# A forgetting-attention and retention block: weights in contiguous chunks, output weights cast by ScalarE, new lags in the work lists, and statistics and value copies on VectorE in the last two units of a sequence

**Profiler page.** The page is one execution under the profiler, slowest core; times in us unless marked ns, Lnnn a source line. Parts: engine busy times, 40 slices in busy tenths (PEclk is TensorE's granted clock), DMA queues, the critical chain, the costliest instruction groups (busy, mean ns, idle before and its releaser), DMA issues.

```text
span 2217.5 us, 57407 instructions; the slowest of 8 cores (2204.9 to 2217.5 us)
## 1 busy us (share of the span) xinstructions
PE 2008.8 (91%) x18752; PEld 999.2 (45%) x18752; DVE 1130.5 (51%) x2986; ACT 1496.4 (67%) x1958; POOL 595.6 (27%) x839
## 2 busy tenths in 40 slices
PE   3578898999999999999998989899999999999997
PEld 2234454545454454444443535454545445444443
DVE  2473746475554644534426564647555464453344
ACT  1133455676777878989973445567677787897995
POOL 0132414141321402302304241414132140230221
PEclk9789999999999999999999999999999999999999
DMA  8952525242332413313314252525233231320212
GB/s 189 203 136 57 126 66 125 59 121 63 90 89 58 102 41 82 89 25 84 83 27 130 78 121 61 120 60 127 62 90 89 68 92 44 83 75 16 65 43 78
DMA packets 248174, 189.24 MB, mean 85 GB/s; under 512 B 201296, under 2 KB 217936, under 8 KB 247888
## 3 DMA queue, kind: packets, MB, share of 16 engines
q1 hardware_dynamic: 241984, 164.56, 29.6%
q10 hardware_dynamic: 5904, 21.01, 4.6%
HBM read 95.34 MB, written 33.55 MB: 58 GB/s over the span
## 4 chain that ended last, share of the span: by engine, by line
PE 67%; DMA 9%; issue 8%; DVE 7%; ACT 5%; POOL 3%; DVEq 0%; SPq 0%; POOLq 0%; ACTq 0%
PE pb L653 32%; PE sc L787 12%; PE O L821 12%; PE pb L720 5%; ACT PT L944 4%; DMA VA<-w_in 3%; PE sc L798 2%; DMA xd<-x 1%; DMA RT<-rot 1%; DMA y<-xd 1%; DVE mm L1074 1%; DMA uT<-xn 1%; DMA gfox<-x 1%; DVE mixed L1173 1%; DVE mm L1072 1%
## 5 line engine op out<-in xcount | busy, mean ns | idle before, releaser
L944 ACT ACTIVATE PT<-sc,B 128x1024 bf16<-128x1024 f32 x896 | 972.9, 1114 | 221.2 <-PE O L821 114.5
L653 PE MATMUL pb<-W,uT 128*128 128x512 bf16 x3072 | 804.5, 386 | 75.9 <-DVE mm L1074 43.0
L821 PE MATMUL O<-VA,PT 128*128 128x65 bf16 x8448 | 429.5, 195 | 23.6 <-ACT PT L944 12.0
L821 PEld LDWEIGHTS O<-VA,PT 128*128 128x128 bf16 x8448 | 338.2, 98 | 222.2 <-issue 176.2
L787 PE MATMUL sc<-QS,K 64*128 64x512 bf16 (+1 forms) x1152 | 405.0, 374 | 29.5 <-ACT PT L944 25.5
L789 PE MATMUL sc<-QSW,K 64*128 64x512 bf16 (+1 forms) x1152 | 406.6, 375 | 0.0
L653 PEld LDWEIGHTS pb<-W,uT 128*128 128x128 bf16 x3072 | 257.3, 99 | 329.6 <-issue 138.0
L1197 POOL TENSOR_TENSOR rot<-mm 128x256 bf16<-128x256 f32 x128 | 93.6, 731 | 1021.4 <-DVE mm L1074 1021.4
L653 PE MATMUL pb<-WO,mixT 128*128 128x512 bf16 x1024 | 265.1, 381 | 3.9 <-DVE mm L1074 3.5
L787 PEld LDWEIGHTS sc<-QS,K 64*128 64x128 bf16 x1152 | 95.1, 93 | 370.0 <-issue 360.3
L947 ACT ACTIVATE PT<-sc 128x1024 bf16<-128x1024 f32 x128 | 131.1, 1025 | 108.3 <-PE sc L798 90.0
(11 more groups left out here) (103 smaller groups left out, 2199.4 us busy)
## 6 DMA issues: line engine op xcount, KB each, us to landing
x_s<-x SPq DMA_DIRECT2D x62, 512.0 KB, 3.7
xd<-x SPq DMA_DIRECT2D x62, 512.0 KB, 3.9
y<-xd SPq DMA_DIRECT2D x61, 512.0 KB, 2.7
VA<-w_in ACTq DMA_DIRECT2D x32, 512.0 KB, 15.6
QSW<-QS SPq DMA_DIRECT2D x128, 64.0 KB, 2.0
cst<-cossin SPq DMA_DIRECT2D x64, 96.0 KB, 2.0
VA<-w_out ACTq DMA_DIRECT2D x8, 512.0 KB, 9.6
gfox<-x SPq DMA_DIRECT2D x4, 512.0 KB, 11.5
```

Of the source, the lines that this page charges most:

```text
L653: ins = e.matmul(out, lhsT=lhsT(kc), rhs=rhs(kc), start=(kc == 0), stop=(kc == 7))
L821: ins = e.matmul(O[:, c0:c0 + 65], lhsT=PT[:, n % 2, b * 512 + t * 128:b * 512 + (t + 1) * 128], rhs=VA[:, 2 * k + b, h, :], start=(begin ...
L944: e.activation(out=PT[:, n % 2, :], in_=sc[n % 2][:, :], func=AF.Exp, scale=0.125, bias=B[:, k, h:h + 1]).then_inc(expd, 1)
```

**Timings so far.**

| | before |
|---|---|
| time, median of 3 runs | 2223.15 us (2221.38 to 2329.8) |
| time of the profiled execution | 2219.06 us |
| its span, slowest core (all: 2204.9 to 2217.5) | 2217.5 us |
| TensorE (PE) busy | 2008.8 us, 91% |
| ScalarE (ACT) busy | 1496.4 us, 67% |
| VectorE (DVE) busy | 1130.5 us, 51% |
| GpSimd (POOL) busy | 595.6 us, 27% |
| granted clock of TensorE, mean of the slowest core | 0.976 |

**Computes.**

```python
u = rms_norm(x, pre_norm_gain)                     # x (16, 4096, 1024) float32
proj = einsum('bsd,de->bse', u, w_in)              # w_in (1024, 4104)
fq, fk, fv, fz, ff, rq, rk, rv, rz = split(proj)   # 512 each, ff 8
c = cumsum(log_sigmoid(ff + fox_forget_bias))      # per head
fox = softmax(fq fk^T / 8 + c[t] - c[s], causal) @ fv      # 8 heads of 64
ret = chunkwise_retention(rotary(rq), rotary(rk), rv)      # 4 heads of 128, group norm
mixed = concat(fox * silu(fz), ret * silu(rz))
y = x + rms_norm(mixed @ w_out, post_norm_gain)    # w_out (1024, 1024)
```

**Change tried.**

`w_in` is handed over as `w_ch`, in which each chunk of 128 rows by 1,024 columns is one contiguous block; before, a chunk was 1,024 columns out of rows of 4,104. The cast of the eight `w_out` chunks (times 0.5) goes from VectorE to ScalarE, with a semaphore `casto` of its own. In units with `gi % 8 >= 6` of both sequences, the sum of squares of `x` and of the output product, which ScalarE took with its Square function, comes from VectorE's `bn_stats` and `bn_aggr`, and VectorE copies `rv` out of its bank. The model in `order` lets chunks land at 28 + 2.4 j us in place of 12 + 1.9 j, starts TensorE at 27.0 in place of 12.5, and has other lags. The small tiles of statistics become parts of one tile, and semaphores are added (not shown).

```diff
@@ -32,7 +32,7 @@
 
 
 
-LAG = {"ev": 0.1, "ea": 0.1, "qsw": 0.2, "ffa": 0.1, "lf": 2.0, "cume": 0.05, "cumv": 1.5, "fke": 0.1, "fqe": 0.1, "qsw2": 1.2, "fve": 0.1, "fzt": 0.05, "fzg": 1.8, "rke": 0.7, "rkp": 2.7, "rqe": 0.1, "rqp": 1.5, "rt": 3.0, "kdp": 2.8, "cs": 1.8, "rve": 0.65, "rzt": 0.05, "rzg": 1.2, "xt": 0.1, "xs": 4.4, "xm": 5.3, "xn": 6.5, "xl": 7.4, "x3": 14.0, "sd": 0.1, "gn1": 0.4, "gn2": 4.0, "sta": 0.7, "stc": 1.5, "osq": 0.05, "og": 1.2, "om": 1.0, "of": 2.8, "ys": 4.7, "xr": 6.21, "mt": 0.2, "ep": 0.3, "fzgate": 2.2, "ogate": 5.0}
+LAG = {"ev": 0.05, "ea": 0.1, "qsw": 0.2, "ffa": 0.1, "lf": 2.0, "cume": 0.05, "cumv": 1.5, "fke": 1.3, "fqe": 0.7, "qsw2": 1.8, "fve": 0.1, "fzt": 0.05, "fzg": 1.8, "rke": 0.7, "rkp": 2.7, "rqe": 0.1, "rqp": 1.5, "rt": 3.3, "kdp": 2.8, "cs": 1.8, "rve": 0.65, "rzt": 0.05, "rzg": 1.2, "xt": 0.1, "xs": 4.4, "xm": 5.6, "xn": 6.5, "xl": 8.6, "x3": 12.8, "sd": 0.7, "gn1": 0.4, "gn2": 4.0, "sta": 0.7, "stc": 1.5, "osq": 0.05, "og": 0.9, "om": 2.2, "of": 2.8, "ys": 4.7, "xr": 6.81, "mt": 0.2, "ep": 0.3, "fzgate": 2.2, "ogate": 5.6}
 
 
 def make_consts(seq_len):
@@ -335,7 +335,7 @@
     landed = []
     chunks = [(piece, kc) for piece in PIECES for kc in range(1 if piece == "ff" else 8)]
     for j, (piece, kc) in enumerate(chunks):
-        landed.append(12 + 1.9 * j)
+        landed.append(28 + 2.4 * j)
         arrival[piece] = landed[j]
         at(landed[j], "wc", piece, kc)
         at((0.1, 0.2, 0.3, 4.1, 5.4, 6.7)[j] if j < N_SLOT else landed[j - N_SLOT] + 1.2, "wl", piece, kc)
@@ -347,7 +347,7 @@
     at(51.5, "xn", 4)
     at(52.5, "xl", 5)
     at(53, "xr", 0)
-    clock[0] = 12.5
+    clock[0] = 27.0
     for gi in range(-1, nq + 1):
         if gi == nq:
             g0 = 4 * gi - 4
@@ -382,7 +382,7 @@
     NG = NSEQ * NT
     NQS = NT // 4
     x_d = nc.dram_tensor("x", [NTOK, D_MODEL], F32, kind="ExternalInput").ap()
-    win_d = nc.dram_tensor("w_in", [D_MODEL, D_IN], F32, kind="ExternalInput").ap()
+    wch_d = nc.dram_tensor("w_ch", [4 * D_MODEL, 1024], F32, kind="ExternalInput").ap()
     wout_d = nc.dram_tensor("w_out", [D_MODEL, D_MODEL], F32, kind="ExternalInput").ap()
     g2_d = nc.dram_tensor("g2", [1, D_MODEL], F32, kind="ExternalInput").ap()
     wff_d = nc.dram_tensor("w_ff", [128, 64], F32, kind="ExternalInput").ap()
@@ -417,6 +417,7 @@
     for piece in PIECES:
         for kc in range(1 if piece == "ff" else 8):
             CHUNK[(piece, kc)] = len(CHUNK)
+    N_IN = CHUNK[("o", 0)]
     CAST_AFTER = {}
     for (piece, kc), j in CHUNK.items():
         CAST_AFTER[piece] = j + 1
@@ -536,6 +538,13 @@
                 return xd[:, :]
             return gfox[:, 2 * (g - 2):2 * (g - 1), :].rearrange("p a b -> p (a b)")
 
+        def cast(e, j):
+
+            if j < N_IN:
+                e.wait_ge(castd, j + 1)
+            else:
+                e.wait_ge(casto, j - N_IN + 1)
+
         def xd_of(g):
 
             if g < NG - 4 or g == NG - 1:
@@ -562,6 +571,16 @@
         def on_act(gi):
 
             return gi % NQS <= 3
+
+        def late(gi):
+
+            return 0 <= gi < NG // 4 and gi % NQS >= 6
+
+        def late_x(g):
+            return g >= 5 and late((g - 5) // 4)
+
+        def late_o(g):
+            return late(g // 4 + 1)
 
         def col(t):
             return (t % 2) * 16 + (t // 2) * 8
@@ -737,7 +756,7 @@
                 elif s[0] == "o":
                     g, half, j = s[1], s[2], s[3]
                     if g == 0 and j == 0 and half == 0:
-                        e.wait_ge(castd, CAST_AFTER["o"])
+                        cast(e, len(CHUNK) - 1)
                     if j == 0 and half == 0:
                         e.wait_ge(d_mt[g % 2], 16 * (g // 2 + 1))
                     proj("o", (g, half), j, bank("o", g, half)[:, :], lambda kc: mixT[:, g % 2, kc, :],
@@ -831,14 +850,19 @@
                     kc = s[2]
                     j = CHUNK[(piece, kc)]
                     if j >= N_SLOT:
-                        e.wait_ge(castd, j - N_SLOT + 1)
+                        cast(e, j - N_SLOT)
                     if piece == "ff":
                         e.dma_start(out=slot(j, 64), in_=wff_d[:, :]).then_inc(c_w[j % N_SLOT], 16)
                     elif piece == "o":
                         e.dma_start(out=slot(j), in_=wout_d[kc * 128:(kc + 1) * 128, :]).then_inc(c_w[j % N_SLOT], 16)
                     else:
-                        e.dma_start(out=slot(j), in_=win_d[kc * 128:(kc + 1) * 128, SRC[piece]:SRC[piece] + 1024]
-                                    ).then_inc(c_w[j % N_SLOT], 16)
+                        r0 = (j - 1) * 128
+                        e.dma_start(out=slot(j), in_=wch_d[r0:r0 + 128, :]).then_inc(c_w[j % N_SLOT], 16)
+                elif s[0] == "wc" and s[1] == "o":
+                    kc = s[2]
+                    j = CHUNK[("o", kc)]
+                    e.wait_ge(c_w[j % N_SLOT], 16 * (j // N_SLOT + 1))
+                    e.activation(out=WO[:, kc, :], in_=slot(j), func=AF.Copy, scale=0.5).then_inc(casto, 1)
                 elif s[0] == "xe" and s[1] % 2 == 0:
                     g = s[1]
                     e.wait_ge(xpd, g + 1)
@@ -850,7 +874,7 @@
                     full(e, "o", g - 2, 1)
                     e.activation(out=mixT[:, g % 2, 0:4, :].rearrange("p a b -> p (a b)"), in_=sc[g % 2][:, 0:512],
                                  func=AF.Copy).then_inc(d_mt[g % 2], 8)
-                elif s[0] == "xs":
+                elif s[0] == "xs" and not late_x(s[1]):
                     g = s[1]
                     if g < 4:
                         e.wait_ge(d_x0[g], 16)
@@ -876,7 +900,8 @@
                     p = bank("cum", gi)
                     full(e, "cum", gi)
                     if gi == 2:
-                        e.wait_ge(castd, len(CHUNK))
+                        cast(e, N_IN - 1)
+                        cast(e, len(CHUNK) - 1)
                     if q == 0 and gi > 0:
                         e.wait_ge(pvd, FIRST[(gi - 1, 7)] + 2)
                     if gi > 1:
@@ -915,13 +940,13 @@
                             e.wait_ge(gnd, g)
                         e.activation(out=gret[:, :, :].rearrange("p a b -> p (a b)"), in_=bank("rz", g)[:, :],
                                      func=AF.Tanh, scale=0.5).then_inc(thrd, 1)
-                elif s[0] == "rve":
+                elif s[0] == "rve" and not late(s[1] // 4):
                     g = s[1]
                     full(e, "rv", g)
                     if g > 0:
                         full(e, "rkv", g - 1)
                     e.activation(out=rv[:, :], in_=bank("rv", g)[:, :], func=AF.Copy).then_inc(pb_free[USE[("rv", g)] % 3], 1)
-                elif s[0] == "osq":
+                elif s[0] == "osq" and not late_o(s[1]):
                     g, half = s[1], s[2]
                     full(e, "o", g, half)
                     if g > 1:
@@ -952,7 +977,7 @@
         def _(e):
             e.memset(nones[:, :], -1.0).then_inc(set_n, 1)
             for s in ORDER:
-                if s[0] == "wc":
+                if s[0] == "wc" and s[1] != "o":
                     piece = s[1]
                     if piece == "ff":
                         e.wait_ge(c_pack, 16)
@@ -962,9 +987,6 @@
                     if piece == "ff":
                         e.tensor_tensor(out=W[:, :, FF:FF + 8], in0=slot(j, 64).rearrange("p (a b) -> p a b", a=8),
                                         in1=ap(pack, 140, 156, [1, 8], [0, 8]), op=ALU.mult).then_inc(castd, 1)
-                    elif piece == "o":
-                        e.tensor_scalar(out=WO[:, kc, :], in0=slot(j), scalar1=0.5, scalar2=None,
-                                        op0=ALU.mult).then_inc(castd, 1)
                     else:
                         c0 = PIECE_DST[piece]
                         if piece == "fqk":
@@ -983,6 +1005,46 @@
                     full(e, "o", g - 2, 1)
                     e.tensor_copy(out=mixT[:, g % 2, 4:8, :].rearrange("p a b -> p (a b)"), in_=sc[g % 2][:, 512:1024]
                                   ).then_inc(d_mt[g % 2], 8)
+                elif s[0] == "xs" and late_x(s[1]):
+                    g = s[1]
+                    k = g % 2
+                    n = sum(late_x(m) for m in range(g))
+                    e.wait_ge(d_x, 16 * (g - 3))
+                    e.wait_ge(rsxd, g - 1)
+                    if n > 0:
+                        e.wait_ge(axd, n)
+                    for half in range(2):
+                        e.bn_stats(out=bnx[:, half, :], in_=x[:, half * 512:(half + 1) * 512]).then_inc(bxd, 1)
+                    e.wait_ge(bxd, 2 * (n + 1))
+                    if n > 0:
+                        e.wait_ge(sqx, g)
+                    e.wait_ge(d_u[(g - 1) % 4], 16 * ((g - 1) // 4 + 1))
+                    e.bn_aggr(out=mvx, in_=bnx[:, :, :]).then_inc(axd, 1)
+                    e.wait_ge(axd, n + 1)
```

(44 more changed lines are left out.)

**Predicted.** The prediction took TensorE to bound the kernel, busy 2008.8 of 2217.5 us. From 2223 us it took 18 for chunks, 3 for output casts and 3 for late units, lists 0: 2199 us, range 2183 to 2217.

**Outcome.** Run time went down by 2.6%.

The kernel after takes 2164.76 us (median of 4 runs, the lowest 2163.64), against 2223.04 us for the kernel before on the same chip. The ratio is 0.9739 with a 95% interval of 0.9716 to 0.9761, so the change saves about 58 us, or 2.6%.

What follows compares the result with a forecast made beforehand.

Steps and rivals of the forecast that it cites:

- The step on the pace of the chunks: Weight loading at the start: contiguous w_in chunks come near w_out's speed, 2.0 us each, so 22 us for 32 chunks.
- The step from the pace to the gain: Start, 40 to 120 us: TensorE has 35 us idle to give, part of it stays; 18 us counted as gain.
- The step on the lists: New order of the engines' instruction lists: taken as 0, with 5 us to either side.
- The step on the output casts: Start, 120 to 170 us: eight casts of 0.68 us leave busy VectorE for ScalarE, 3 us at most.
- the step on the late units: Late units of both sequences: moving some 24 us of ScalarE's work per sequence returns 1 or 2 us each, about 3 us.
- The rival: Queues ordered for chunks 2.4 us apart hold evictions and exponentials back, transfers stay slow: 2232 us; no separate chance given.

**Why the prediction missed.**

The forecast was 2199 us, a gain of 24 us with a range of 2183 to 2217 us. The kernel took 2164.8 us, a gain of 58 us. The direction was right, and the chance given to a gain over 2% was far too small.

**The main cause** of the measured outcome is that a chunk of `w_in` whose rows lie end to end lands in 8.6 us in place of 15.6 us; with full transfer engines most slices moved 147 to 182 GB/s before, and 235 to 354 GB/s in the kernel after. With the contiguous chunks alone, and all else as in the kernel before, the time fell by 32 us (2187.9 and 2189.9 us, ratio 0.9854), and TensorE's waits for weight casts fell from 41.6 to 14.6 us. With `w_in` put back into its rows in the changed kernel, about 30 us came back (2191.1 to 2196.4 us). **The second cause** is the new table of lags: added to the contiguous chunks it brought 22 us more, to 2166.2 us, with nothing else of the change in the kernel.

*The step on the pace of the chunks named the right mechanism, and its number came out in part by luck.* It put the chunks at 2.0 us each. In the kernel after the 32 casts run from 25.8 to 86.4 us, which is 60.6 / 31 = 1.95 us. But with contiguous chunks and the old lists they run from 25.4 to 79.1 us, 1.73 us each, and with the new lags but the old landing times from 25.7 to 77.3 us, 1.66 us each: the pace of 1.95 us comes with the later landing times in the new model, and the transfers alone brought the last cast 35.7 us forward from 114.8 us, where 22 us had been counted. The step rested on `w_out`, whose rows lie end to end and which landed in 9.6 us while `w_in` took 15.6. That comparison was weak: on cores 1, 2, 4 and 6 of the same execution `w_out` took 14.5 to 16.1 us, and with contiguous chunks alone it took 14.7 us on the slowest core, beside 8.9 for `w_in`. The better sign was the rate, most slices at 147 to 182 GB/s with full engines. The forecast also called the engines full in every slice; they were from 40 to 110 us, but two slices near 30 us were busy 40 to 80%.

*The step from the pace to the gain was too small: 18 us forecast, about 32 measured.* It looked for idle time of TensorE only between 40 and 120 us. There the windows did give what was counted, though with faster chunks than it counted on: TensorE is busy 62.75 us with contiguous chunks alone, before 45.06 us, 17.7 us more. But in the first 40 us it is busy 5.2 us more (10.07 against 4.88), and from 120 to 200 us 7.3 us more (69.6 against 62.3). The first goes with the tiles of `x`, which are loaded on the same transfer engines as the first chunks: the second pair of tiles, with a median of 19.9 us from issue to landing before, took 13.7 us, and the first unit's forget gate came 6 us earlier; putting `w_in` back into its rows in the changed kernel moved it back by the same 6 us. The three together are 30.2 us. The faster transfers helped what shares their engines, and the sum left that out. The forecast also named only one of TensorE's waits for weight casts, 32.1 us, and left out the other, of 9.9 us.

*The step on the lists failed: 0 with 5 us to either side forecast, over 20 us measured.* The table of lags decides the order of the steps in each engine's list and adds no work, so no row of costs showed it. But rows of waits of the kernel before did:

```profile
PE pb L653 <- DVE mm L1074: 46.5, 43, 4.4
```

```profile
L1072 DVE TENSOR_TENSOR mm<-pb,cst 128x512 f32<-128x512 f32 x128 | 88.0, 688 | 117.7 <-PE pb L653 115.5
```

TensorE waited 46.5 us over the span for a `pb` bank that VectorE's rotary product still held, and VectorE for its part stood idle 117.7 us ahead of that product, 115.5 of them for banks that TensorE had not filled. In the kernel with contiguous chunks the new lags cut the first wait from 46.9 to 33.6 us and the second from 119.0 to 96.2 us, and the fourteen middle intervals between units got 18.4 us shorter (1807.8 to 1789.4 us by the medians of the cores). The saving comes as about a microsecond in most units, and the largest single step, 109.0 to 104.1 us, lies early in the second sequence. Not all of it is idle time: of the 24.0 us between the spans of the slowest cores 14.3 are, and 9.7 are busy time of TensorE, whose mean granted clock was 0.981 in place of 0.978. Thirteen lags were changed at once, and which of them do it stays open. The landing times in the model, which were also changed, had no part in it that the runs show: with the old ones the kernel took 2166.2 us, with the new ones, output casts on ScalarE and no late work on VectorE 2165.9 us.

*The step on the output casts, 3 us, and the step on the late units, 3 us, came to less beside the new lags.* With contiguous chunks and lags but without either, and with the old landing times, the kernel took 2166.2 us, against 2164.8 us with all: 1.4 us, inside the intervals. Beside the old lists the two together took off 4.2 us (2188.9 to 2184.7 us), where intervals overlap too, so part of the 6 us that were counted may have been there to gain, and the lags may take the same idle time. The late work on VectorE by itself, in the changed kernel, is worth nothing that the runs show: without it the kernel took 2165.9 us. The forecast had a reason in its own rows, TensorE busy 154.75 of 160 us, and still counted 3 us; it also put ScalarE's relief at 24 us per sequence, and over both sequences it was 28.5 us (1503.1 to 1474.6). The eight casts on ScalarE weren't tried by themselves.

*The rival did not come about.* It had the transfers as slow as before and the lists, set for chunks 2.4 us apart, holding evictions up, for 2232 us. The transfers were not slow, and with `w_in` in its rows and the new lists, which is the case that it described, the kernel still gained about 26 us on the one before (2191.1 to 2196.4 us, ratio 0.9884).

The page "HBM Reference" of the Trainium skill, section "Specifications (TRN2)", says that two cores that stream at once from the memory they share get about 358 GB/s each. The kernel after comes near that: six slices of 328 to 352 GB/s stand in a row, with transfer engines fully busy. As an upper limit the traces do not show it, since single slices of the kernel before reach 381 and 402 GB/s. In the kernel before, full engines moved 147 to 182 GB/s in most slices, so a busy share alone did not say that such a rate was reached.

**What to carry to other kernels.**

Compare bytes per second with the busy share of the transfer engines: where one stream moves half of what another does at the same busy share, the layout in memory is the suspect. Do not go by the time from issue to landing alone: `w_out`, whose layout never changed, landed in 5.7 to 14.7 us from kernel to kernel. A weight can be laid out by chunks before it is handed to the kernel. When a start that is bound by loads gets faster, count the whole stretch until the engines run full, and the other transfers that share the queue's engines, not just the waits for that load. A change of a static order has no row of its own; look at the waits of the bounding engine for others, summed over the span, because a microsecond in each of sixteen units is as much as a large wait at the start. Their sum says where a gain can lie and not how large it will be: here 13.3 of 46.9 us of the largest wait went.

**What the runs showed of the hardware.**

Reading 128 rows of 4 KB that lie 16,416 bytes apart took much longer than reading the same rows end to end: 15.6 against 8.6 us from issue to landing on the slowest cores (14.0 to 15.9 against 7.8 to 8.7 us over all cores), with eight cores doing it at once, 5904 packets and 21.01 MB in both, and the packets' time at 4.6% of 2217.5 us (102 us) against 3.0% of 2162.1 us (65 us). A shift of all rows by 32 bytes, tried in one execution, did not make the chunks slower: 8.0 us. What about the 16,416 bytes is slow, and whether one core alone would show it, the runs leave open.
